# Stick-breaking key blocks taken two at a time in two-bank PSUM units, with the feed-forward on the two banks that remain

## The chip, the cores and the metric

The kernel runs on the 8 cores of one Trainium2 chip, the same program on each. Each core has its own engines: PE (TensorE, matmuls), ACT (ScalarE, functions), DVE (VectorE), POOL (GpSimd) and SP, which here only issues loads. An engine works off its own list in order and waits on semaphores for the others. PSUM, where matmuls write, has eight banks of 512 fp32 columns. The metric is the device time in microseconds of the slowest core.

## The reference, cut to what matters

One decoder layer over 4 sequences of 4096 tokens with 1024 features. Each core has 2048 tokens of one sequence and also computes keys and states for the 2048 before. The part that the change touches is the attention of 8 heads of 64:

```
log_beta = jax.nn.log_sigmoid(z)                    # z = q.k / sqrt(d)
log_one_minus = jnp.where(causal, jax.nn.log_sigmoid(-z), 0.0)
tail = lax.cumsum(log_one_minus, axis=3, reverse=True) - log_one_minus
w = jnp.where(causal, jnp.exp(log_beta + tail), 0.0)
return jnp.einsum('bhqk,bhkd->bhqd', w, vf)
```

A key's weight is its own beta times the product of (1 - beta) over all later keys up to the query. Behind it stand an output projection, a LayerNorm, and a feed-forward: gate and up (1024 to 2816), a causal convolution of width 3 on the gate, SiLU(gate) * up, down (2816 to 1024), and a second LayerNorm.

## The kernel before

The 4096 tokens are eight tiles of 512 (four blocks of 128). Every tile goes through `phase_A` (projections) and `phase_B` (gated linear attention); tile 3 has one block (15) of attention and output, and tiles 4 to 7 have all. `phase_C` is the attention, `phase_D` the output projection, `phase_E` gate/up and `phase_F` down. The attention of tiles 5, 6 and 7 is merged with the feed-forward of the tile before: both are generators, and `merge` takes a step of the one or the other so that their shares done stay equal (`nC` and `nEF` are the numbers of steps). So a merged stage has a gate/up half (24 of 72 feed-forward steps) and a down half (48). Tile 4's attention and the last feed-forward run alone. Barriers stand between the phases. Order on each engine is the order in which `op` is called; `op` adds waits by buffer names. Nearly all matmuls are recorded by the one helper line L245, activations by L251, DVE operations by L254, L258, L261 and L265.

Attention goes over (head, key block) in blocks of 128 keys by up to 512 queries, as a pipeline of three steps. `st1` makes the scores z (one matmul) and then, on ACT, exp and ln(1 + .), which is -log(1 - beta). `st2` makes the scores again in another bank, adds to them with the constant triangle `NEGUB` the sum over later keys within the block, and ACT's exp gives the weights `WT`. `st3` multiplies them with the values (`VA`, 65 columns, the last of which sums the weights), and DVE folds the result into `OACC`: the accumulated part is multiplied by 1 minus the sum of the new block's weights, then the new part is added. In a step of the generator stand `st1` of block t, `st2` of t-1 and `st3` of t-2. All three take their bank from a ring of four (`attn`, banks 0 to 3).

Gate/up takes one of 22 feature chunks per step: `s1` loads the weights and issues 8 gate and 8 up matmuls of 512 columns, `s2` on DVE copies both out of PSUM and does the convolution, `s3` is Silu on ACT and a product on POOL. The ring `ffn` has banks 4 to 7, so two chunks have banks of their own. Silu needs another function table on ACT than exp and ln, hence two table loads per chunk in a merged stage. Down (`phase_F`) makes two passes of two token blocks each, with four banks; each pass reads all 22 weight slices `WDR` (two slots), and at its end come two LayerNorms.

Of the kernel before, what the change touches and what calls it, by code (L numbers as in the profile page):

```python
# [6 lines left out]
F32 = mybir.dt.float32  # L7
# [140 lines left out]
def build_program(debug=None):  # L148
# [44 lines left out]
    MASKNEGB = sb("MASKNEGB", [P, P], BF16)  # L193
    MODP = sb("MODP", [P, 48], F32)
# [12 lines left out]
    ARENA_BYTES = 116 * 1024  # L207
# [24 lines left out]
    PB = [nc.alloc_psum_tensor(f"PB{i}", [P, 512], F32) for i in range(8)]  # L232
    PT = PB[7][:, :].bitcast(BF16)
    PTK = ("PB", 7)
    pools = {"gen": [0, 1, 2, 3, 4, 5, 6], "attn": [0, 1, 2, 3], "ffn": [4, 5, 6, 7]}
    pbi = {"gen": 0, "attn": 0, "ffn": 0}
# [40 lines left out]
    vcopy(MASKNEGB[:], CF[:, C_MASKNEG:C_MASKNEG + 128], ["CF"], ["MASKNEGB"])  # L277
    IDF = CF[:, C_ID:C_ID + 128]
# [98 lines left out]
    ES = [cv.take([P, 512], F32) for _ in range(2)]  # L377
    SQ8 = ES[0].rearrange("p (h d) -> p h d", h=8)
    SPB = [cv.take([P, 512], BF16) for _ in range(3)]
    WT = [cv.take([P, 512], BF16) for _ in range(3)]  # L380
# [202 lines left out]
    def phase_C(wt):  # L583
# [3 lines left out]
        blocks = [(h, kb) for h in range(8) for kb in range(qb_last + 1)]  # L587
        ctx = {}

        def prep(n):  # L590
            h, kb = blocks[n]
            gi = h // 2
            qa = max(kb, qb_first)
            lc0 = (qa - 4 * wt) * 128
            N = 512 - lc0
            c = dict(h=h, kb=kb, gi=gi, qa=qa, lc0=lc0, N=N, nq=N // 128, diag=kb >= qb_first,
                     kt=KT[:, gi, kb * 128:(kb + 1) * 128], qt=QT[:, h, lc0:512],
                     rd=[("KT", gi, kb // 4), "QT"], s2=n % 2, s3=n % 3)
            ctx[n] = c
            return c  # L600

        def st1(n):
            c = prep(n)
            N = c["N"]
            pz, bz = nb("attn")
            mm(pz[:, 0:N], c["kt"], c["qt"], True, not c["diag"], c["rd"], [bz])
            if c["diag"]:
                mm(pz[:, 0:128], IDB[:], MASKNEGB[:], False, True, ["IDB", "MASKNEGB"], [bz])
            act(ES[c["s2"]][:, 0:N], pz[:, 0:N], AF.Exp, [bz], [("ES", c["s2"])])
            act(SPB[c["s3"]][:, 0:N], ES[c["s2"]][:, 0:N], AF.Ln, [("ES", c["s2"])], [("SPB", c["s3"])], bias=1.0)  # L610

        def st2(n):
            c = ctx[n]
            N = c["N"]
            pc_, bc = nb("attn")
            mm(pc_[:, 0:N], c["kt"], c["qt"], True, False, c["rd"], [bc])
            if c["diag"]:
                mm(pc_[:, 0:128], IDB[:], MASKNEGB[:], False, False, ["IDB", "MASKNEGB"], [bc])
            mm(pc_[:, 0:N], NEGUB[:], SPB[c["s3"]][:, 0:N], False, True, ["NEGUB", ("SPB", c["s3"])], [bc])
            act(WT[c["s3"]][:, 0:N], pc_[:, 0:N], AF.Exp, [bc], [("WT", c["s3"])])  # L620
# [23 lines left out]
        nblk = len(blocks)  # L644
# [64 lines left out]
    def phase_E(wt):  # L709
# [57 lines left out]
    def phase_F(wt):  # L767
        for ps in range(2):
            banks = [[nb("ffn"), nb("ffn")] for _ in range(2)]
            for fc in range(NFC):  # L770
# [3 lines left out]
                for jb in range(2):  # L774
                    jq = ps * 2 + jb
                    for hf in range(2):
                        bank, bk = banks[jb][hf]
                        mm(bank[:, :], ACTT[:, fc, jq * 128:(jq + 1) * 128], WDR[s][:, hf * 512:(hf + 1) * 512],
                           fc == 0, fc == NFC - 1, [("ACTT", fc), ("WDR", s)], [bk])
                yield  # L780
            for jb in range(2):
                jq = ps * 2 + jb
                blk = 4 * wt + jq
                for hf in range(2):
                    bank, bk = banks[jb][hf]
                    vstt(U2[:, hf * 512:(hf + 1) * 512], X1[:, jq, hf * 512:(hf + 1) * 512], ALPHA, bank[:, :],
                         ALU.mult, ALU.add, [("X1", jq), bk], ["U2"])
                layer_norm(U2, "U2", LN2G[:], "LN2G", LN2B[:], "LN2B", U2, "U2")
                r0 = (blk - 16) * 128
                ld(out_d[r0:r0 + 128, :], U2, ["U2"], [("OUT", blk)], q="pool")  # L790
# [155 lines left out]
```

How the kernel before makes its waits and increments, by code:

```python
    def replay(self, ename, h):  # L139
        for waits, fn, inc in self.eng[ename]["insts"]:
            for n, v in waits:
                h.wait_ge(self.sems[n], v)
            if fn is not None:
                ins = fn(h)
                ins.then_inc(self.sems[inc[0]], inc[1])
```

## Time and profile before

| | us |
|---|---|
| median of 2 runs | 3874.44 (3873.32 to 3875.55) |
| the profiled execution | 3874.99 |
| its span on the slowest core (core 7) | 3873.1 |
| spans of the eight cores | 3853.3 to 3873.1 |
| PE busy | 2437.3 (63%) |
| DVE busy | 1983.0 (51%) |
| ACT busy | 1725.0 (45%) |

The shares of busy time are means over stages that differ. A row of stretches gives, for one stretch of the span, its length and the busy time of PE, PE's weight loads, DVE, ACT and POOL with the number of instructions, then the clock granted to PE as a share of full speed, the DMA engines' busy share and GB/s. A row of a timeline gives start, duration, engine, line, operation, operands, how many in a row (x), and in brackets the idle time before it and what ended that. Durations of matmuls overlap, since they are pipelined. A row of groups gives the count, the busy time, the mean of one in ns, and the idle time before them.

### The profile page before, as it was taken

What the parts mean: (1) busy time and instruction counts of PE and PEld (TensorE: products, weight loads), DVE (VectorE), ACT (ScalarE), POOL (GpSimd) and SP (SyncE); (2) the same over time, 40 slices, a digit from 0 to 9 for tenths busy, and PEclk for the clock granted to TensorE, in tenths of its full rate; (3) what the DMA queues carried; (4) which work ended last, traced back from release to release, by engine and by line L of the source; (5) the groups of instructions that cost most, each with busy time, mean ns of one, the idle gap of its engine ahead of it and who ended that gap; (6) DMA issues with size and microseconds to landing.
All of it is one profiled execution on the core that took longest, in us unless ns stands there. A gap on an engine that the chain in (4) does not pass through costs nothing.

```text
span 3873.1 us, 50433 instructions; the slowest of 8 cores (3853.3 to 3873.1 us)
## 1 busy us (share of the span) xinstructions
PE 2437.3 (63%) x12652; PEld 1125.5 (29%) x12652; DVE 1983.0 (51%) x4796; ACT 1725.0 (45%) x3460; POOL 192.0 (5%) x182
## 2 busy tenths in 40 slices
PE   4843342484767547777754777777456777784673
PEld 0322221353422224333222423333124332231221
DVE  0132333343455554675665467655554775655662
ACT  0000000180189701779860167888302889894010
POOL 1002200000000000110000001000000110000010
PEclk8865665655799867889886778899767889997797
DMA  9438843203200012211112211011121110111233
GB/s 196 144 128 104 114 115 119 87 2 120 61 1 1 28 50 61 72 55 39 58 44 74 61 60 55 30 48 53 52 75 56 50 50 28 44 45 55 71 101 100
DMA packets 191142, 262.07 MB, mean 68 GB/s; under 512 B 90498, under 2 KB 90643, under 8 KB 190227
## 3 DMA queue, kind: packets, MB, share of 16 engines
q1 hardware_dynamic: 110468, 215.31, 18.2%
q0 software_dynamic: 74064, 26.25, 5.7%
q10 hardware_dynamic: 6336, 17.30, 1.4%
q8 instruction: 118, 1.93, 0.2%
q14 instruction: 156, 1.28, 0.1%
HBM read 260.42 MB, written 34.11 MB: 76 GB/s over the span
## 4 chain that ended last, share of the span: by engine, by line
PE 37%; ACT 18%; DVE 17%; DMA 13%; issue 12%; DVEq 1%; ACTq 1%; POOL 0%; SPq 0%; POOLq 0%
PE PB L245 36%; ACT ARENA L251 15%; DVE ARENA L258 6%; DVE ARENA L254 4%; ACT L251 2%; DMA wu_s<-w_ff_up 2%; DMA ARENA<-win_s 2%; DMA ARENA<-w_down 2%; DMA ARENA<-w_ada 2%; DVE ARENA L261 2%; DVE ARENA L265 2%; DMA ARENA<-wd_s 1%; DVE STAT L666 1%; DMA ARENA<-wout_s 1%; PE PB L248 1%
## 5 line engine op out<-in xcount | busy, mean ns | idle before, releaser
L245 PE MATMUL PB<-ARENA 128*128 128x512 bf16 (+4 forms) x5064 | 1077.9, 369 | 367.0 <-DVE ARENA L258 99.3
L251 ACT ACTIVATE ARENA<-PB 128x512 bf16<-128x512 f32 (+6 forms) x2067 | 986.3, 513 | 477.9 <-PE PB L245 371.9
L245 PE MATMUL PB<-ARENA,KT 128*128 128x512 bf16 (+2 forms) x1920 | 631.5, 369 | 227.0 <-ACT ARENA L251 133.7
L245 PEld LDWEIGHTS PB<-ARENA 128*128 128x128 bf16 (+2 forms) x5064 | 498.0, 106 | 865.0 <-issue 614.6
L251 ACT ACTIVATE ARENA<-ARENA 128x512 bf16<-128x512 f32 (+5 forms) x1080 | 613.7, 568 | 177.9 <-DVE HALO L265 84.4
L251 ACT ACT_TABLE_LOAD x146 | 187.3, 1283 | 879.0 <-PE PB L245 809.3
L245 PE MATMUL PB<-ARENA,NEGUB 128*128 128x512 bf16 (+1 forms) x960 | 358.6, 374 | 189.3 <-ACT ARENA L251 182.0
L258 DVE TENSOR_TENSOR ARENA<-ARENA,STAT 128x256 f32<-128x256 f32 (+3 forms) x802 | 344.0, 429 | 108.0 <-ACT STAT L251 24.2
L254 DVE TENSOR_SCALAR STAT<-PB 128x4 f32<-128x4 f32 (+3 forms) x920 | 147.9, 161 | 430.4 <-PE PB L245 426.8
L258 DVE TENSOR_TENSOR ARENA<-ARENA,PB 128x256 f32<-128x256 f32 (+2 forms) x768 | 317.1, 413 | 82.5 <-DVE ARENA L258 3.2
L245 PEld LDWEIGHTS PB<-ARENA,KT 128*128 128x128 bf16 x1920 | 189.1, 99 | 440.0 <-issue 377.3
L245 PE MATMUL PB<-VA,ARENA 128*128 128x65 bf16 x3264 | 268.0, 199 | 61.2 <-ACT ARENA L251 8.9
L265 DVE COPY ARENA<-PB 128x512 f32<-128x512 f32 (+5 forms) x249 | 140.5, 565 | 309.6 <-PE PB L245 264.6
L251 ACT ACTIVATE STAT<-STAT 128x1 f32<-128x1 f32 (+2 forms) x134 | 27.7, 206 | 594.7 <-DVE STAT L668 420.1
L248 PE MATMUL PB<-CF,ARENA 128*128 128x128 f32 x392 | 91.6, 416 | 283.5 <-DVE ARENA L258 123.4
L245 PEld LDWEIGHTS PB<-VA,ARENA 128*128 128x128 bf16 x3264 | 181.4, 100 | 292.5 <-issue 267.5
L261 DVE SCALAR_TENSOR_TENSOR ARENA<-ARENA,SMALL 128x512 f32<-128x512 f32 (+1 forms) x184 | 196.2, 1066 | 51.8 <-DMA ARENA<-w_out 32.8
L245 PEld LDWEIGHTS PB<-ARENA,NEGUB 128*128 128x128 bf16 x960 | 95.1, 99 | 413.6 <-issue 387.1
L254 DVE TENSOR_SCALAR ARENA<-PB,MODP 128x128 bf16<-128x128 f32 x392 | 158.6, 410 | 90.2 <-PE PB L248 45.5
L258 DVE TENSOR_TENSOR ARENA<-ARENA 128x256 bf16<-128x256 f32 (+2 forms) x171 | 96.3, 579 | 181.9 <-ACT STAT L251 84.8
L258 POOL TENSOR_TENSOR ARENA<-ARENA 128x512 bf16<-128x512 f32 x88 | 106.2, 1207 | 1161.6 <-DVE ARENA L254 505.6
L248 PEld LDWEIGHTS PB<-CF,ARENA 128*128 128x128 f32 x392 | 76.2, 220 | 300.7 <-issue 300.7
(61 smaller groups left out, 1206.7 us busy)
## 6 DMA issues: line engine op xcount, KB each, us to landing
ARENA<-wd_s SPq DMA_DIRECT2D x176, 256.0 KB, 2.6
ARENA<-wg_s SPq DMA_DIRECT2D x110, 256.0 KB, 2.6
ARENA<-win_s SPq DMA_DIRECT2D x50, 512.0 KB, 3.8
ARENA<-xw SPq DMA_DIRECT2D x49, 512.0 KB, 3.6
ARENA<-w_ada SPq DMA_DIRECT2D x12, 2048.0 KB, 13.2
ARENA<-wu_s SPq DMA_DIRECT2D x88, 256.0 KB, 2.6
ARENA<-win_s SPq DMA_DIRECT2D x78, 256.0 KB, 3.1
ARENA<-w_down ACTq DMA_DIRECT2D x22, 512.0 KB, 3.7
```

Source lines behind the costliest of these rows:

```text
L245: return S.op("pe", lambda e: e.matmul(out, lhsT=lhsT, rhs=rhs, start=start, stop=stop), reads, writes)
L248: return S.op("pe", lambda e: e.transpose(out=out, in_=in_, identity=ident), reads, writes)
L251: return S.op("act", lambda e: e.activation(out=out, in_=in_, func=func, bias=bias, scale=scale), reads, writes)
L254: return S.op(eng, lambda e: e.tensor_scalar(out=out, in0=in0, scalar1=s1, scalar2=s2, op0=op0, op1=op1), reads, writes)
L258: return S.op(eng, lambda e: e.tensor_tensor(out=out, in0=in0, in1=in1, op=op), reads, writes)
L261: return S.op(eng, lambda e: e.scalar_tensor_tensor(out=out, in0=in0, scalar=scalar, in1=in1, op0=op0, op1=op1), reads, writes)
L265: return S.op(eng, lambda e: e.tensor_copy(out=out, in_=in_), reads, writes)
L666: S.op("dve", lambda e, hf=hf: e.bn_stats(out=STAT[:, 32 + 6 * hf:38 + 6 * hf], in_=Ut[:, hf * 512:(hf + 1) * 512]), [uk], [("BN", hf)])
```

## The change

Key blocks below the diagonal are taken in pairs. PSUM is allocated as four two-bank tensors `PP0` to `PP3`. A unit's scores for both blocks go to `PP0` and its weights to `PP1`; exp, ln and exp are each one ACT instruction over 2 x 512 columns. Within a pair the earlier block's weights also need the whole later block's sum, for which a matmul with an all -1 matrix `NEGONESB` is added. Value matmuls of both blocks accumulate in one bank (ring `po`, banks 4 and 5), so DVE folds once per pair. Diagonal blocks stay single units, in the same two-bank tensors. The feed-forward keeps banks 6 and 7: one chunk of gate/up at a time, with `s2` of the chunk before put ahead of `s1`, and down in four passes of one token block, each reading all 22 slices. `ES2` is one buffer instead of two, the buffers of ln and of the weights two pairs instead of three blocks.

```diff
-    pools = {"gen": [0, 1, 2, 3, 4, 5, 6], "attn": [0, 1, 2, 3], "ffn": [4, 5, 6, 7]}
+    PZ2, PC2 = PP[0], PP[1]
+    pools = {"gen": [0, 1, 2, 3, 4, 5, 6], "po": [4, 5], "ffn": [6, 7]}
...
-        blocks = [(h, kb) for h in range(8) for kb in range(qb_last + 1)]
+        units = []
+        for h in range(8):
+            kb = 0
+            while kb <= qb_last:
+                if kb + 1 < qb_first:
+                    units.append((h, [kb, kb + 1]))
+                    kb += 2
+                else:
+                    units.append((h, [kb]))
+                    kb += 1
...
+            for bi in range(nbk):
+                mm(PZ2[:, bi * 512:bi * 512 + N], c["kts"][bi], c["qt"], True, not c["diag"], c["rds"][bi], [("PB", bi)])
...
+            act(ES2[:, 0:nbk, 0:N], pzv, AF.Exp, pk, ["ES2"])
+            act(SP2[c["s"]][:, 0:nbk, 0:N], ES2[:, 0:nbk, 0:N], AF.Ln, ["ES2"], [("SP2", c["s"])], bias=1.0)
...
+                mm(dst, NEGUB[:], SP2[s][:, bi, 0:N], False, last, ["NEGUB", ("SP2", s)], [bk])
+                if nbk == 2 and bi == 0:
+                    mm(dst, NEGONESB[:], SP2[s][:, 1, 0:N], False, True, ["NEGONESB", ("SP2", s)], [bk])
...
+            act(WT2[s][:, 0:nbk, 0:N], pcv, AF.Exp, pk, [("WT2", s)])
...
+                for bi in range(nbk):
+                    mm(po[:, qi * 65:(qi + 1) * 65], WT2[s][:, bi, qi * 128:(qi + 1) * 128], VA[:, kbs[bi], h, :],
+                       bi == 0, bi == nbk - 1, [("WT2", s), ("VA", kbs[bi]), "VA1"], [bo])
...
+            if 0 <= i - 1 < NFC:
+                s2(i - 1)
             if i < NFC:
                 s1(i)
-            if 0 <= i - 1 < NFC:
-                s2(i - 1)
...
-        for ps in range(2):
-            banks = [[nb("ffn"), nb("ffn")] for _ in range(2)]
+        for jq in range(4):
+            banks = [nb("ffn"), nb("ffn")]
             for fc in range(NFC):
...
-            nC = 8 * (4 * wt + 4) + 2
-            nEF = NFC + 2 + 2 * (NFC + 2)
+            nC = 8 * (2 * wt + 4) + 2
+            nEF = NFC + 2 + 4 * (NFC // 2 + 1)
```

PE in a gate/up step of the merged stage of tile 5, before (`PB<-ARENA,KT` scores, `NEGUB` the sum, `VA` the value matmuls, `PB<-ARENA` gate and up):

```order
L245 MATMUL PB2<-ARENA,KT 128x512
L245 MATMUL PB2<-ARENA,NEGUB 128x512
L245 MATMUL PB3<-VA,ARENA 128x65 x4
L245 MATMUL PB6<-ARENA 128x512 x8
L245 MATMUL PB7<-ARENA 128x512 x8
L245 MATMUL PB0<-ARENA,KT 128x512
L245 MATMUL PB1<-ARENA,KT 128x512
```

Of four banks each block takes three in turn, and the bursts alternate between banks 4, 5 and 6, 7. PE at such a step after, with two pairs in it:

```order
L248 MATMUL PP0<-ARENA,KT 128x512 x2
L248 MATMUL PP1<-ARENA,KT 128x512
L248 MATMUL PP1<-ARENA,NEGUB 128x512
L248 MATMUL PP1<-ARENA,NEGONESB 128x512
L248 MATMUL PP1<-ARENA,KT 128x512
L248 MATMUL PP1<-ARENA,NEGUB 128x512
L248 MATMUL PP2<-VA,ARENA 128x65 x8
L248 MATMUL PP3<-ARENA 128x512 x16
L248 MATMUL PP0<-ARENA,KT 128x512 x2
```

Now each burst writes `PP3`, scores always go to `PP0` and weights to `PP1`, and a pair has one matmul more than its two blocks had.

DVE around such a step, before (`STAT<-PB` and the two lines after it fold a block; `COPY`, `CAST` take gate and up out of PSUM):

```order
L254 TENSOR_SCALAR STAT<-PB3 128x4
L258 TENSOR_TENSOR ARENA<-ARENA,STAT 128x4x64
L258 TENSOR_TENSOR ARENA<-ARENA,PB3 128x4x64
L265 COPY ARENA<-PB4 128x512
L265 CAST ARENA<-PB5 128x512
```

The copy frees banks that the burst after the next one writes. DVE there after:

```order
L257 TENSOR_SCALAR STAT<-PP2 128x4
L261 TENSOR_TENSOR ARENA<-ARENA,STAT 128x4x64
L261 TENSOR_TENSOR ARENA<-ARENA,PP2 128x4x64
L268 COPY ARENA<-PP3 128x512
L268 CAST ARENA<-PP3 128x512
```

DVE's own order around a step is the same; what moved is that the copy is of the chunk whose two banks the next burst writes, and that it is emitted ahead of that burst.

SP issues 88 loads of down weights (`wd_s`, 256 KB each) per feed-forward of tiles 4 to 7 where it issued 44.

## Rows read from the trace of the kernel before

**Rows 1.** Busy time by stretch: tile 3's, tile 4's attention, merged halves, lone feed-forward.
```profile
768.00:886.00 118.00, 93.42 (x528) 53.83 (x528) 60.04 (x262) 91.58 (x388) 0.00 (x0) 0.50 0.01 2
1073.00:1347.00 274.00, 190.35 (x1133) 69.28 (x1133) 155.94 (x472) 242.81 (x486) 0.00 (x0) 0.96 0.00 1
1552.60:1767.00 214.40, 165.78 (x783) 67.36 (x784) 147.58 (x326) 165.44 (x249) 25.22 (x21) 0.87 0.19 57
1767.00:2018.00 251.00, 184.84 (x1106) 75.64 (x1104) 147.97 (x413) 205.62 (x402) 2.84 (x4) 0.91 0.17 51
2239.00:2475.00 236.00, 184.91 (x859) 73.53 (x858) 157.44 (x357) 182.35 (x281) 25.27 (x21) 0.83 0.18 52
2475.00:2760.00 285.00, 210.48 (x1255) 84.67 (x1253) 168.94 (x475) 240.86 (x467) 2.88 (x5) 0.93 0.15 45
2983.00:3221.00 238.00, 186.11 (x929) 75.13 (x929) 168.06 (x389) 199.20 (x312) 26.39 (x21) 0.87 0.17 52
3221.00:3542.00 321.00, 237.79 (x1407) 94.41 (x1406) 190.23 (x540) 275.65 (x531) 2.81 (x4) 0.93 0.13 40
3641.00:3747.00 106.00, 81.36 (x354) 33.81 (x354) 90.25 (x148) 14.29 (x22) 23.56 (x20) 0.97 0.39 115
3747.00:3873.00 126.00, 56.16 (x174) 15.95 (x174) 29.22 (x43) 3.80 (x11) 4.50 (x6) 0.76 0.34 104
```

**Rows 2.** Groups by form: ACT's ln, exp, exp of 512 columns, ln of 128.
```profile
L251 ACT ACTIVATE ARENA<-ARENA 128x512 bf16<-128x512 f32 x736 | 464.8, 631 | 68.7 <-ACT ARENA L251 1.5
L251 ACT ACTIVATE ARENA<-PB 128x512 f32<-128x512 f32 x736 | 436.0, 592 | 78.2 <-PE PB L245 76.3
L251 ACT ACTIVATE ARENA<-PB 128x512 bf16<-128x512 f32 x736 | 426.9, 580 | 0.0
...
L251 ACT ACTIVATE ARENA<-ARENA 128x128 bf16<-128x128 f32 x160 | 49.8, 311 | 15.3 <-ACT ARENA L251 0.7
```

**Rows 3.** Timeline, ACT, down half of tile 5: two Ln in a row.
```profile
1850.89 0.63 ACT L251 ACTIVATE ARENA<-ARENA 128x512 bf16<-128x512 f32 x1
...
1852.59 0.63 ACT L251 ACTIVATE ARENA<-ARENA 128x512 bf16<-128x512 f32 x1
```

**Rows 4.** Timeline, ACT, one gate/up step of tile 5: table loads and Silu.
```profile
1612.77 1.28 ACT L251 ACT_TABLE_LOAD   x1 [1.35 <-PE PB L245]
...
1617.59 1.28 ACT L251 ACT_TABLE_LOAD   x1
1618.88 0.63 ACT L251 ACTIVATE ARENA<-ARENA 128x512 f32<-128x512 f32 x1
1621.85 1.28 ACT L251 ACT_TABLE_LOAD   x1 [2.33 <-PE PB L245]
```

**Rows 5.** Timeline, PE: value matmuls and bursts, tile 5, then lone feed-forward.
```profile
1616.02 0.28 PE L245 MATMUL PB<-VA,ARENA 128*128 128x65 bf16 x4
1616.25 5.30 PE L245 MATMUL PB<-ARENA 128*128 128x512 bf16 x16
...
3671.65 3.61 PE L245 MATMUL PB<-ARENA 128*128 128x512 bf16 x16 [1.10 <-DVE ARENA L265]
```

**Rows 6.** Timeline, DVE, same step: fold of a block, copy of the gate.
```profile
1616.42 0.16 DVE L254 TENSOR_SCALAR STAT<-PB 128x4 f32<-128x4 f32 x1 [1.04 <-PE PB L245]
...
1617.55 0.68 DVE L265 COPY ARENA<-PB 128x512 f32<-128x512 f32 x1
```

**Rows 7.** Timeline, ACT, down half of tile 5: a LayerNorm.
```profile
1878.29 0.50 ACT L251 ACTIVATE STAT<-STAT 128x1 f32<-128x1 f32 x2 [3.33 <-DVE STAT L668]
...
1884.64 0.60 ACT L251 ACTIVATE ARENA<-PB 128x512 f32<-128x512 f32 x1 [2.46 <-PE PB L245]
```

**Rows 8.** Timeline, lone down part: one slot's matmuls, last LayerNorm.
```profile
3776.62 1.02 PE L245 MATMUL PB<-ARENA 128*128 128x512 bf16 x4 [1.32 <-DMA ARENA<-wd_s]
...
3780.49 1.02 PE L245 MATMUL PB<-ARENA 128*128 128x512 bf16 x4 [1.34 <-DMA ARENA<-wd_s]
...
3859.08 0.69 DVE L261 SCALAR_TENSOR_TENSOR ARENA<-ARENA,PB 128x512 f32<-128x512 f32 x1 [3.55 <-DMA out<-ARENA]
```

More of the change, by code:

```diff
@@ L193, in build_program @@
     MASKNEGB = sb("MASKNEGB", [P, P], BF16)
+    NEGONESB = sb("NEGONESB", [P, P], BF16)
     MODP = sb("MODP", [P, 48], F32)
@@ L376, in build_program @@
     base2 = cv.off
[L377 to L380, printed above, removed]
+    ES2 = cv.take([P, 2, 512], F32)
+    SQ8 = ES2[:, 0, :].rearrange("p (h d) -> p h d", h=8)
+    SP2 = [cv.take([P, 2, 512], BF16) for _ in range(2)]
+    WT2 = [cv.take([P, 2, 512], BF16) for _ in range(2)]
     OACC = cv.take([P, 4, 8, 64], F32)
@@ L603, in st1 @@
             c = prep(n)
[L604 to L610, printed above, removed]
+            N, nbk = c["N"], c["nb"]
@@ L612, in st2 @@
         def st2(n):
             c = ctx[n]
[L614 to L620, printed above, removed]
+            N, nbk, s = c["N"], c["nb"], c["s"]
@@ new lines, in st2 @@
+            for bi in range(nbk):
+                bk = ("PB", 2 + bi)
+                dst = PC2[:, bi * 512:bi * 512 + N]
+                mm(dst, c["kts"][bi], c["qt"], True, False, c["rds"][bi], [bk])
+                if c["diag"]:
+                    mm(PC2[:, 0:128], IDB[:], MASKNEGB[:], False, False, ["IDB", "MASKNEGB"], [bk])
+                last = not (nbk == 2 and bi == 0)
+                mm(dst, NEGUB[:], SP2[s][:, bi, 0:N], False, last, ["NEGUB", ("SP2", s)], [bk])
+                if nbk == 2 and bi == 0:
+                    mm(dst, NEGONESB[:], SP2[s][:, 1, 0:N], False, True, ["NEGONESB", ("SP2", s)], [bk])
@@ L642, in st3 @@
                     vtt(oa, oa, po3[:, :, 0:64], ALU.add, [("OACC", h), bo], [("OACC", h)])
-        nblk = len(blocks)
+        nblk = len(units)
         for t in range(nblk + 2):
@@ L654, in phase_C @@
         for jq in jqs:
-            vtt(SQ8, OACC[:, jq], OACC[:, jq], ALU.mult, [("OACC", h) for h in range(8)], [("ES", 0)])
-            S.op("dve", lambda e: e.reduce_sum(out=STAT[:, 24:32], in_=SQ8, axis=AX.X), [("ES", 0)], ["SS8"])
+            vtt(SQ8, OACC[:, jq], OACC[:, jq], ALU.mult, [("OACC", h) for h in range(8)], ["ES2"])
+            S.op("dve", lambda e: e.reduce_sum(out=STAT[:, 24:32], in_=SQ8, axis=AX.X), ["ES2"], ["SS8"])
             vts(STAT[:, 24:32], STAT[:, 24:32], 1.0 / 64.0, RMS_EPS, ALU.mult, ALU.add, ["SS8"], ["SS8"])
@@ L773, in phase_F @@
                 ld(WDR[s], WD_S[fc], [("WD_S", fc)], [("WDR", s)])
[L774 to L783, printed above, removed]
-                for hf in range(2):
[L785 to L790, printed above, removed]
-                yield
+                for hf in range(2):
+                    bank, bk = banks[hf]
+                    mm(bank[:, :], ACTT[:, fc, jq * 128:(jq + 1) * 128], WDR[s][:, hf * 512:(hf + 1) * 512],
+                       fc == 0, fc == NFC - 1, [("ACTT", fc), ("WDR", s)], [bk])
+                if fc % 2 == 1:
+                    yield
+            blk = 4 * wt + jq
+            for hf in range(2):
+                bank, bk = banks[hf]
+                vstt(U2[:, hf * 512:(hf + 1) * 512], X1[:, jq, hf * 512:(hf + 1) * 512], ALPHA, bank[:, :],
+                     ALU.mult, ALU.add, [("X1", jq), bk], ["U2"])
+            layer_norm(U2, "U2", LN2G[:], "LN2G", LN2B[:], "LN2B", U2, "U2")
+            r0 = (blk - 16) * 128
+            ld(out_d[r0:r0 + 128, :], U2, ["U2"], [("OUT", blk)], q="pool")
+            yield
     def phase_EF(wt):
```

35 lines of the change are left out of this document (21 added, 14 removed).

## The prediction

> **What bounds the kernel now.** I read the busy time by stage first, because the page's shares (PE 63%, ACT 45%) average over stages with different limits [rows 1]. The change touches the attention of tile 3, of tile 4, the three merged stages (attention of tiles 5, 6, 7 beside the feed-forward of the tile before) and the lone feed-forward at the end. The projections, GLA and the output projection keep their code and their banks.
>
> Tile 4's attention runs alone: ACT is busy 243 of 274 us [rows 1]. In steady state two Ln begin 1.70 us apart [rows 3], which is the whole ACT work of one 512-query block (exp, Ln, exp; 592, 631, 580 ns each, overlapping [rows 2]). So ACT is the bound there, and a shorter ACT chain shortens the stage.
>
> In a merged stage the gate/up half and the down half differ. In the first, ACT is busy 165 of 214, 182 of 236 and 199 of 238 us [rows 1]. The timeline of one step tells why [rows 4]: from one exp table load (1612.77) to the next (1621.85) are 9.08 us and two blocks; ACT finishes its Silu at 1619.5 and waits 2.33 us for PE. PE meanwhile has run its value matmuls, and right behind them the 16 gate/up matmuls, 5.30 us long here [rows 5]. Elsewhere the same 16 take 3.61 us, when the clock is at its full level [rows 5]. Taking 1.7 us per block and the fast burst, the step is 9.08 - 1.69 = 7.4 = 4.0 + 1.70 x 2; I use 4.0 + 1.70 n for n blocks. With 24 steps and 2.69, 3.14, 3.58 blocks per step (nC/nEF of the code) this gives some 200, 218 and 236 us against 214, 236 and 238, so about 30% of the bursts were slow ones.
>
> In the down half ACT is busy 206 of 251, 241 of 285, 276 of 321 us [rows 1]: nearly ACT-bound, with losses at the four LayerNorms, where ACT waits 3.33 us for DVE's statistics and 2.46 us for a PSUM bank [rows 7].
>
> **The change part by part.**
>
> *Wider ACT instructions.* A column costs (631 - 311)/384 = 0.833 ns [rows 2]. A pair therefore needs 1.70 + 3 x 512 x 0.000833 = 2.98 us of ACT instead of 3.40: 0.42 us saved per pair where ACT is the bound. Tile 4 has 8 x 8 pairs: -27 us. PE's work for a pair is two score matmuls, five for the weights (one added) and eight narrow ones, about 7 x 0.226 + 0.35 = 1.9 us at full clock (0.226 is 3.61/16 [rows 5]). With one score unit and one weight unit instead of a ring of four banks, the weights of t-1 can start only when the exp of t-2 has ended, and the next scores come last: about 2.3 us after the unit began on ACT, so 0.7 us are left of 2.98. The diagonal blocks, short on ACT, lose that cover; 0.6 us per head, an estimate, gives 5 us back. Tile 4: **-22 us** (-27 to -10).
>
> The Trainium skill's Perfetto Trace Analysis (Optimizing Scalar/DVE Operations) puts ScalarE's cost per instruction at about 93 ns on SBUF and 51 on PSUM. By it a pair would save only 51 + 93 + 51 = 195 ns, and the sum below would stand some 57 us higher, 14 of it in tile 4 and 43 in the down halves. The spacing of 1.70 less 1.28 of streaming holds the waits between the dependent instructions too, so I keep 0.42.
>
> *Tile 3* (128 queries, clock 0.50, 118 us [rows 1], some 4 of them its end): 0.89 us per block. 56 pairs could save up to 0.42 each (-24), or PE at half clock sets the pace with nine matmuls where eight stood (+12). I take **-12**.
>
> *Gate/up halves.* Two things change at once. The feed-forward has two banks instead of four, so a burst waits for DVE's copy of the burst before; the reordering puts that copy just ahead of the burst in program order. And DVE is in order: ahead of the copy stands the evacuation of the unit whose value matmuls PE has just issued. Now follow a step with two pairs, from the scores that open it: table load 1.30, exp 1.02 and hand-over 0.09, the weights' exp 0.96 after the Ln began, itself 1.01 (4.38); only then is the weight unit free, so after 0.14 five matmuls 1.13, value matmuls 0.45 (6.1); evacuation 1.13 from its first instruction to the copy and 0.1 before it, copy 0.68 and 0.15 (8.2) [rows 6]; burst 3.61, scores 0.65: **12.4 us**. Before, four blocks cost 4.0 + 6.8 = 10.8. A step with one pair: matmuls and value matmuls 1.6, evacuation 1.25, copy 0.8, burst 3.61, scores 0.6: 7.8 against 7.4. Pair and single 10.7, two singles 9.7, one single 7.0, by the same chain with shorter terms. The program order holds, in tile 5: 8, 8, 2, 2, 2 of these five; in tile 6: 11, 4, 4, 2, 1; in tile 7: 15, 0, 5, 2, 0. With the two last steps (no burst, 7 to 8.5 us each) that is 230, 253, 276; with 30% slow bursts (1.69 us each) 241, 264, 287. Against 214, 236, 238: +27, +28, +49, **+104 us** (+70 if every burst is fast, +183 if every one is slow).
>
> The same page (Optimizing Tensor Performance, Matmuls) says that independent matmul groups should rotate through PSUM banks, so that the evacuation of one overlaps the next group. No row of before shows a single-banked burst; the rule speaks against this part, and the chain above is what it would cost here.
>
> *Down halves.* 48 steps with 54, 65, 76 pairs and 22 singles (1.36 us each: tile 4's 274 less 128 x 1.70 and about 13 for the norms at its end, over 32): 191, 224, 256 us of ACT. To it come four LayerNorm waits of 3.3 us (13; the second wait, for a bank, goes, since two units of 3 us now pass before a value bank is needed again), 0.18 us per step because four down matmuls (0.9 us) exceed PE's 0.7 us of slack (9), waits for the down weights in steps with one unit, since two loads must land between two steps (15, 8, 4, estimates), and 9 us that the same account leaves unexplained before. 237, 263, 291 against 251, 285, 321: **-66 us** (-90 to -35).
>
> *Lone feed-forward.* Gate/up there runs at 4.7 us a step with DVE busy 90 of 106 us [rows 1]; DVE's copies still come 4.7 us apart, and the single banks are free 1 us after each copy: 0. The down part reads every weight slice for one block of tokens instead of two: 88 loads, not 44. Two slots give 3.87 us from a slot's matmuls to its next [rows 8], of which 1.02 are matmuls; with two of them (0.6, at half clock 1.0) 3.45 to 3.85 us, so 1.73 to 1.93 a load; I take 1.87, as PE is nearly idle. 4 x 22 x 1.87 = 164, three changes of pass 3, last LayerNorm and store 14 (3859.08 to the end [rows 8]): 181 against 126: **+55** (+43 to +61). In the merged stages the same extra loads lie under attention, at a DMA share of 0.13 to 0.19.
>
> Sum: -22 - 12 + 104 - 66 + 55 = **+59 us** on the profiled execution's 3874.99 us (span 3873.1, 1.9 around it), which stands 0.55 us from the median 3874.44: **3934 us**.
>
> **The rivals.**
> - *The single banks don't bite in the gate/up halves.* If DVE gets to the copy while PE still runs the value matmuls, a step with two pairs is 4.0 + 2 x 2.98 = 10.0, and all three halves come out near +10. Then -22 - 12 + 10 - 80 + 50 = -54: 3821. Against it: copy and burst share the pair of banks, and the evacuation ahead of the copy waits for the value matmuls. 0.2.
> - *ACT stays the bound everywhere.* This would need the burst to end before Silu and its table loads do, that is within 3.2 us of the last exp; then 352 pairs save 0.42 us, -148 + 55: 3782, faster by 2.4%. The burst alone is 3.61. 0.08.
> - *The clock falls in the gaps.* If the gaps of 1.5 and 2 us that a two-pair step opens on PE keep the clock at its lower level, every burst takes 5.30 us and pairs run PE-bound: +183, -35, +61, -12, -5: 4066, slower. Against it: the clock is 0.83 to 0.93 in stages that have such gaps already, 0.96 in tile 4 [rows 1]. It decides from about half of the bursts slow. 0.22.
>
> **How the numbers follow.** Forecast 0.5, rivals 0.2, 0.08, 0.22. A measurement of this kernel tells about 2%, 77 us. The forecast's own range, +10 to +110, lies two thirds below +77. So faster 0.08, same 0.2 + 0.33 and a little of the third rival, 0.55, slower 0.37. The range 3840 to 4015 leaves out the second rival and the far half of the third.
>
> **What the profile after would show.** Exp over 128x1024 at about 1.02 us and Ln at 1.06, 2.98 us apart in tile 4; tile 4 near 252 us. In the gate/up halves PE's first gate matmul released by DVE's copy, 2 us after the last value matmul, and 241, 264, 287 us. In the down halves no ACT wait for a bank behind a LayerNorm. In the lone down part PE waits for the down weights alone, and the part takes about 181 us. I am wrong if the gate matmuls wait for nothing, if wide ACT instructions cost more per column than narrow ones, or if the down halves, with two loads per step, wait for the weights.

## The result, and the profile after

The changed kernel takes 4013.0 us (median of 11 runs, 4003.9 to 4104.9) where the kernel before took 3881.4 beside it (10 runs): ratio 1.034, 95% interval 1.030 to 1.039, so 3.4% slower. The profiled execution has a span of 4003.1 us on its slowest core, 130 more than before.

Busy time by stretch on that core, columns as in [rows 1]: tile 3's and tile 4's attention, then gate/up and down half of the three merged stages, then the lone feed-forward's two parts.

```profile
770.00:861.00 91.00, 68.17 (x582) 50.01 (x583) 28.84 (x132) 76.65 (x215) 0.00 (x0) 0.50 0.01 2
1050.00:1305.00 255.00, 155.00 (x1200) 70.73 (x1200) 91.63 (x280) 226.55 (x296) 0.00 (x0) 0.94 0.00 1
1514.00:1764.00 250.00, 172.21 (x855) 75.51 (x856) 120.86 (x254) 168.30 (x181) 26.86 (x22) 0.85 0.16 47
1764.00:2010.00 246.00, 168.03 (x1113) 75.87 (x1110) 92.25 (x247) 178.52 (x229) 1.68 (x3) 0.93 0.32 99
2233.00:2512.00 279.00, 188.24 (x930) 81.50 (x931) 127.43 (x269) 184.20 (x196) 30.80 (x22) 0.84 0.15 43
2512.00:2782.00 270.00, 186.52 (x1277) 84.71 (x1275) 103.50 (x281) 209.51 (x262) 1.66 (x3) 0.94 0.28 90
3007.00:3317.00 310.00, 204.82 (x999) 88.09 (x1000) 132.69 (x284) 198.36 (x210) 30.96 (x22) 0.82 0.13 38
3317.00:3611.00 294.00, 206.49 (x1451) 94.63 (x1448) 114.22 (x313) 242.05 (x296) 1.99 (x4) 0.94 0.26 83
3708.00:3816.00 108.00, 81.15 (x353) 33.36 (x353) 90.87 (x151) 14.51 (x22) 23.73 (x21) 0.97 0.38 113
3816.00:4003.00 187.00, 87.64 (x175) 12.27 (x175) 28.55 (x42) 3.54 (x10) 4.35 (x6) 0.50 0.46 132
```

ACT is busy less in the down halves and in tile 4, as meant, yet in the gate/up halves it now idles for 82, 95 and 112 us; and the lone down part runs at half clock throughout.

To compare kernels I cut every trace at the same events: tiles 3 and 4 from the first to the last score matmul; a gate/up half from the first burst to the first down matmul, the down half from there to the last output store; the lone down part from the last copy of an up chunk to the end. All in us, from the profiled executions; the last two columns are of the whole kernel. The medians are over all executions, while the ratios leave out executions that fell behind with the cores of one die at a lower granted clock; only for the run with both edits does it matter much here, with 3845.7 us over all six and 3792.5 over the two that count.

| kernel | tile 3 | tile 4 | gate/up halves | down halves | lone down | median | ratio to before |
|---|---|---|---|---|---|---|---|
| before | 106.1 | 261.5 | 218, 240, 244: 702 | 244, 277, 313: 834 | 125 | 3881.4 | 1 |
| after | 90.7 | 240.0 | 250, 278, 310: 838 | 247, 270, 293: 810 | 187 | 4013.0 | 1.034 |
| difference | -15 | -21.5 | +136 | -24 | +62 | | |

The sum, +137, is within 7 us of the difference of the spans; the rest lies in the phases around.

The step of the gate/up half in the trace after, tile 7, PE, DVE and ACT in order of time:

```profile
3219.13 0.38 PE L248 MATMUL PP<-ARENA,KT 128*128 128x512 bf16 x1 [1.63 <-ACT ARENA L254]
...
3220.26 0.65 PE L248 MATMUL PP<-VA,ARENA 128*128 128x65 bf16 x8
...
3221.02 0.16 DVE L257 TENSOR_SCALAR STAT<-PP 128x4 f32<-128x4 f32 x1 [3.87 <-PE PP L248]
...
3222.15 0.69 DVE L268 COPY ARENA<-PP 128x512 f32<-128x512 f32 x1
...
3222.98 5.56 PE L248 MATMUL PP<-ARENA 128*128 128x512 bf16 x16 [2.07 <-DVE ARENA L268]
...
3228.90 1.28 ACT L254 ACT_TABLE_LOAD   x1 [5.37 <-PE PP L248]
...
3234.68 6.53 PE L248 MATMUL PP<-ARENA 128*128 128x512 bf16 x16 [2.09 <-DVE ARENA L268]
```

This is the forecast chain: PE waits for the weights' bank (1.63), issues the value matmuls (3220.26), DVE's fold (3221.02) and copy (3222.15) follow, the burst starts 2.07 us after PE had nothing else, and ACT waits 5.37 us for the scores behind it (2.33 in [rows 4]). One thing is worse than forecast: the bursts take 5.56 and 6.53 us, where the longest I reckoned with was 5.30 [rows 5]. The waits of the same half, in sum (us in total, times, longest):

```profile
ACT L254 <- PE PP L248: 89.1, 20, 6.9
...
PE PP L248 <- DVE ARENA L268: 41.1, 21, 2.4
```

Every burst waits about 2 us for the copy. ACT waited 19.4 us in this half before, and 89.1 now.

ACT itself did what was forecast. Two Ln in a row in tile 4:

```profile
1099.56 1.06 ACT L254 ACTIVATE ARENA<-ARENA 128x1024 bf16<-128x1024 f32 x1
...
1102.54 1.06 ACT L254 ACTIVATE ARENA<-ARENA 128x1024 bf16<-128x1024 f32 x1
```

2.98 us per pair against 2 x 1.70 [rows 3].

In the down half of tile 5, PE and then ACT:

```profile
1861.78 1.20 PE L248 MATMUL PP<-ARENA 128*128 128x512 bf16 x4 [1.95 <-DMA ARENA<-wd_s]
...
1863.56 1.02 ACT L254 ACTIVATE ARENA<-PP 128x1024 f32<-128x1024 f32 x1 [2.99 <-PE PP L248]
```

PE stands 1.95 us at a down weight that hasn't landed, the scores behind it come late, and ACT waits 2.99 us. In all PE waits 18.9 us for these loads in tile 5's down half, 10.7 in tile 6's and 1.3 in tile 7's. In the lone down part the loads are all there is:

```profile
3855.32 1.01 PE L248 MATMUL PP<-ARENA 128*128 128x512 bf16 x2 [2.19 <-DMA ARENA<-wd_s]
3857.33 1.01 PE L248 MATMUL PP<-ARENA 128*128 128x512 bf16 x2 [1.00 <-DMA ARENA<-wd_s]
```

Two matmuls per load, at half clock, PE waiting before each.

### The profile page after: what moved, and what is told of

Read it like the earlier page. It is cut to its first block, busy times and chain, and to the rows that moved or that the text cites. A ratio compares the mean times of both kernels' runs of the same rounds, so it can differ in the third digit from the quotient of the medians.

```text
span 4003.1 us, 45512 instructions; the slowest of 8 cores (3988.3 to 4003.1 us)
## 1 busy us (share of the span) xinstructions
PE 2359.7 (59%) x13060; PEld 1147.1 (29%) x13060; DVE 1601.6 (40%) x3629; ACT 1610.5 (40%) x2236; POOL 200.7 (5%) x182
## 4 chain that ended last, share of the span: by engine, by line
PE 41%; DMA 17%; DVE 15%; ACT 14%; issue 11%; DVEq 1%; ACTq 0%; POOL 0%; SPq 0%; POOLq 0%
PE PP L248 40%; ACT ARENA L254 11%; DMA ARENA<-wd_s 5%; DVE ARENA L261 5%; DVE ARENA L257 4%; DMA wu_s<-w_ff_up 2%; DVE ARENA L268 2%; ACT L254 2%; DMA ARENA<-w_down 2%; DMA ARENA<-w_ada 2%; DMA ARENA<-win_s 2%; DMA ARENA<-wout_s 1%; DVE ARENA L264 1%; DVE STAT L689 1%; PE PP L251 1%
## 5 line engine op out<-in xcount | busy, mean ns | idle before, releaser
L248 PE MATMUL PP<-ARENA 128*128 128x512 bf16 (+4 forms) x5064 | 1128.4, 377 | 561.3 <-DVE ARENA L268 182.7
L254 ACT ACTIVATE ARENA<-PP 128x1024 f32<-128x1024 f32 (+3 forms) x1251 | 902.9, 745 | 554.8 <-PE PP L248 442.9
L248 PE MATMUL PP<-ARENA,KT 128*128 128x512 bf16 (+2 forms) x1920 | 629.7, 374 | 485.5 <-ACT ARENA L254 448.7
L248 PEld LDWEIGHTS PP<-ARENA 128*128 128x128 bf16 (+2 forms) x5064 | 492.5, 106 | 1122.0 <-issue 901.5
L254 ACT ACTIVATE ARENA<-ARENA 128x1024 bf16<-128x1024 f32 (+6 forms) x672 | 529.1, 787 | 139.4 <-DVE HALO L268 84.3
L248 PEld LDWEIGHTS PP<-ARENA,KT 128*128 128x128 bf16 x1920 | 179.9, 103 | 774.6 <-issue 686.1
L248 PE MATMUL PP<-ARENA,NEGUB 128*128 128x512 bf16 (+1 forms) x960 | 368.5, 384 | 0.0
L248 PEld LDWEIGHTS PP<-VA,ARENA 128*128 128x128 bf16 x3264 | 183.9, 104 | 106.5 <-issue 31.1
L248 PE MATMUL PP<-VA,ARENA 128*128 128x65 bf16 x3264 | 206.2, 202 | 6.6 <-DVE STAT L257 5.5
L261 DVE TENSOR_TENSOR ARENA<-ARENA,PP 128x256 f32<-128x256 f32 (+2 forms) x416 | 168.8, 406 | 43.7 <-DVE ARENA L261 0.5
```

The lines of the kernel that those rows point to most:

```text
L248: return S.op("pe", lambda e: e.matmul(out, lhsT=lhsT, rhs=rhs, start=start, stop=stop), reads, writes)
L254: return S.op("act", lambda e: e.activation(out=out, in_=in_, func=func, bias=bias, scale=scale), reads, writes)
L261: return S.op(eng, lambda e: e.tensor_tensor(out=out, in0=in0, in1=in1, op=op), reads, writes)
```

## The experiments

The theory to test: the feed-forward on two banks makes each burst wait for DVE's copy, which stands behind the fold of the unit just issued; that wait, not the pairs, costs the gate/up halves their time, and the four passes cost the lone part. The main rivals: the pairs' own single score and weight units fill the step whatever the banks; or it is the clock. The table gives what the twelve kernels took (cut as above); the runs stand under it.

| run | tile 4 | gate/up halves | down halves | lone down | median | ratio (95%) |
|---|---|---|---|---|---|---|
| copy behind its burst | 240.5 | 207, 217, 238: 661 | 249, 270, 295: 813 | 186 | 3842.5 | 0.987 (0.983 to 0.991) |
| lone down in two passes | 239.6 | 249, 280, 327: 857 | 250, 279, 303: 831 | 131 | 3979.4 | 1.025 (1.020 to 1.029) |
| both of these | 240.1 | 207, 222, 242: 671 | 250, 274, 294: 817 | 130 | 3845.7 (3792.5) | 0.976 (0.972 to 0.980) |
| filled gaps | 240.0 | 239, 266, 297: 801 | 251, 273, 309: 833 | 185 | 3981.0 | 1.024 (1.020 to 1.027) |
| pairs in tiles 3, 4 only | 240.0 | 220, 239, 244: 703 | 244, 276, 312: 831 | 129 | 3835.0 | 0.989 (0.988 to 0.991) |
| feed-forward part alone | as before | 283, 304, 322: 908 | 252, 281, 313: 846 | 183 | 4153.6 | 1.072 (1.070 to 1.074) |
| three banks, copy ahead | 252.2 | 211, 232, 250: 693 | 252, 271, 297: 820 | 184 | 3877.8 | 1.001 (0.998 to 1.003) |
| copy behind, lone in one pass | 240.2 | 211, 222, 237: 670 | 250, 271, 296: 816 | 74 | 3718.0 | 0.960 (0.958 to 0.961) |
| four weight slots | 239.5 | 256, 277, 311: 844 | 223, 257, 290: 770 | 116 | 3900.5 | 1.003 (1.000 to 1.006) |
| single blocks, copy behind | as before | 230, 253, 266: 749 | 255, 279, 312: 846 | 186 | 4025.8 | 1.033 (1.026 to 1.039) |
| copy behind, three banks, slots, one pass | 240.1 | 213, 231, 245: 688 | 219, 256, 291: 766 | 74 | 3706.8 | 0.954 (0.951 to 0.957) |
| the same with two banks | 239.9 | 207, 219, 233: 658 | 219, 256, 291: 766 | 74 | 3671.5 | 0.946 (0.943 to 0.949) |

### The copy behind its own burst

```diff
-            if 0 <= i - 2 < NFC:
-                s3(i - 2)
             if 0 <= i - 1 < NFC:
-                s2(i - 1)
+                s3(i - 1)
             if i < NFC:
                 s1(i)
+                s2(i)
```

> The changed kernel, with DVE's copies of a gate/up chunk emitted right behind its own burst, so that they stand in DVE's list ahead of the fold of the next unit and no longer behind the fold of the last one. If the wait of the burst for that copy (2.07 us in each of some 62 merged steps of the changed kernel, 121 us by its list of waits) is what lengthens the gate/up halves, the waits for the copy go and the three halves lose 110 to 135 us together; with it the time falls to 3880 to 3905, at par with before. If the slow bursts (5 to 6.5 us instead of 3.61) come from that gap too, another 40 to 70 us go and it is 3810 to 3865, faster than before. If the single weight unit holds the step, PE only waits elsewhere, and no more than 40 us go (3970 or more).

Two banks, pairs and four passes stay; only Silu (`s3`) moves along, one step earlier, and its share is not separated. The gate/up halves fall from 838 to 661 us, 41 below the kernel before, and the kernel is 1.3% faster than before. That is the second of the three expectations: of the 177 us, 121 are the waits for the copy, which are gone, and 46 are shorter bursts (what the 66 bursts took beyond 3.61 us each falls from 70 to 24 us in sum). A step in tile 7:

```profile
3052.59 0.41 PE L248 MATMUL PP<-VA,ARENA 128*128 128x65 bf16 x8
...
3052.84 3.62 PE L248 MATMUL PP<-ARENA 128*128 128x512 bf16 x16
...
3054.83 0.69 DVE L268 COPY ARENA<-PP 128x512 f32<-128x512 f32 x1 [0.48 <-PE PP L248]
...
3057.02 1.28 ACT L254 ACT_TABLE_LOAD   x1 [0.73 <-PE PP L248]
```

The burst follows the value matmuls at once, at full clock; DVE copies the gate half while the up half is still being computed, and the banks are free long before the next burst. ACT waits 0.73 us instead of 5.37. A two-pair step takes 10.03 us where nothing else delays it, and 11.0 in the mean of the three halves (13.7 after). Of 66 bursts 51 are under 4.2 us. So two banks are enough, if the copy isn't queued behind a fold that waits for the matmuls just ahead of the burst.

### The lone down part in two passes, and both edits

In the last feed-forward alone, down is done as before the change, in two passes over four banks:

```diff
-            yield from phase_F(wt)
+            yield from (phase_F2(wt) if wt == 7 else phase_F(wt))
```

> The changed kernel with the down part of the last, lone feed-forward as before: two passes, four banks, 44 loads of down weights. If the loads at the end cost what the two profiles say (184 against 126 us), this gives 58 us back: about 3955. If the lone part is slower because PE's clock is at its lower level there (0.50 granted after, 0.76 before), the two passes bring the clock back too, within the same 58 us; less than 40 us would mean that something else at the end is slower.

> Both edits: copies right behind their burst, and two passes in the lone down part. If the two costs are independent the gains add: 3750 to 3845 with fast bursts, 3820 to 3850 without, so 1 to 3% faster than before; if the weight unit holds the gate/up step, 3910 or more.

The lone down part goes from 187 to 131 and 130 us, so the two further passes cost some 56 us there. The whole kernels say the same. With the edit alone the median falls by only 34 us, but the cores differ: on cores 0 to 3, at a granted clock of 0.78 to 0.79, the spans of the profiled execution are 55 us below those after (medians 3939.0 and 3993.6). The 857 us of gate/up in the table are core 7's, at 0.76; the median of the eight cores is 837, as after. With both edits the 3792.5 us are 50 below the first run, and the ratio falls from 0.987 to 0.976.

### The gaps filled

```diff
             if i < NFC:
+                if wt < 7:
+                    for _ in range(6):
+                        mm(PB[0], IDB[:], QT[:, 0, :], True, True, ["IDB", "QT"], [("PB", 0)])
                 s1(i)
```

Six matmuls whose result nobody reads, into the score bank, in the 2 us in which PE waits for the copy. They themselves wait for the exp that still reads that bank (1.49 us in the step below), so part of the gap stays.

> The changed kernel with six idle matmuls of 512 columns, written into the score bank and never read, ahead of each gate/up burst in the merged stages, while PE waits for the copy. If the bursts are slow because PE stood idle before them, most bursts come back to about 3.6 us and the three halves lose 60 to 100 us (about 3920 to 3950). If the bursts are slow for another reason, or the gap earlier in the step sets the clock, they stay at 5 to 6.5 us and the time stays at 4013 or rises by up to 30 us, because a step with one pair has less than 1.3 us to fill.

PE's timeline in tile 5, the six and the burst:

```profile
1607.12 1.46 PE L248 MATMUL PP<-ARENA,IDB 128*128 128x512 bf16 x6 [1.49 <-ACT ARENA L254]
1608.41 3.62 PE L248 MATMUL PP<-ARENA 128*128 128x512 bf16 x16
```

In tiles 5 and 6, 40 of 44 bursts now take under 4.2 us (20 of 44 after), and although PE does more work the halves are 11, 12 and 13 us shorter. In tile 7 the cores differ. On the profiled core, at a granted clock of 0.82, and on one other, 14 of 22 bursts take over 4.2 us, mostly 4.4; on the six others at most one does (0.92 on core 0). By the median of the eight cores the three halves take 788 us, 49 less than after (837). So the gaps do lower the clock, and filling them gives back 37 us on this core and 49 by the median. The steps stay long: two pairs with a burst of 3.61 us still mostly take 12.3 to 13.5 (10.0 in the first experiment). The chain is the larger part, the clock the smaller. The 309 us of tile 7's down half, which has no fill, are not its cost: two cores took 309 and 310 us, the six others 291 to 297 (292 to 297 after).

### Pairs where the attention runs alone

Tiles 3 and 4 keep the pairs; the merged stages take `phase_C` of before, and the feed-forward has four banks again.

```diff
-            merge(phase_C(wt), phase_EF(wt - 1), nC, nEF)
+            merge(phase_C1(wt), phase_EF(wt - 1), nC, nEF)
```

> Pairs only where the attention runs alone (tiles 3 and 4); merged stages and feed-forward as before the change, with four banks. If wide ACT instructions pay where ACT is the bound, and nothing else of the pairs reaches the other stages: tile 4's stage near 255 us (277 before), tile 3's attention 10 to 20 us shorter, every other stage within 5 us of before: some 3842 us, ratio 0.991 (0.988 to 0.995). Rival, that the pairs' single score and weight units cost as much as they save: both stages within 5 us of before, ratio 1.000.

Tile 4 takes 240.0 us as after, the merged stages are within 4 us of before, and the kernel gains 1.1%. The pairs as such pay, and tiles 3 and 4 give what the whole change gave there.

### The feed-forward part alone

Attention by single blocks everywhere; two banks, copy ahead of the burst and four passes as in the change.

> The other half of the change alone: attention by single blocks in a ring of four banks as before, feed-forward on two banks with the copy ahead of the burst and down in four passes. Theory A, that the burst's wait for the copy behind the fold costs the gate/up halves their time whatever the attention does: some 2 us a step, the three halves 221, 243, 246 before become about 260, 285, 290, the lone down part 184 for 126, the down halves 0 to 30 us longer for the double loads: 4060 to 4100 us, ratio 1.05 to 1.06, worse than the whole change. Theory B, that the long chain of two wide units is what fills the step and the bank wait is only where it shows: the halves stay within 10 us each of before, only the lone part and the loads cost: 3940 to 3980, ratio 1.02 to 1.03.

The waits in tile 7's gate/up half:

```profile
ACT L254 <- PE PP L248: 93.2, 20, 5.8
...
PE PP L248 <- DVE ARENA L268: 43.2, 21, 2.1
```

The same 2 us per burst and the same wait of ACT as with pairs. The gate/up halves rise by 206 us, more than in the whole change and more than expected (some 125), and the kernel is 7.2% slower. So the loss is that of the feed-forward, and the pairs win part of it back; the rival that the two wide units fill the step falls. Of 66 bursts 62 take over 4.2 us, at a granted clock of 0.77 to 0.79: the clock makes the chain's cost larger here too.

### Three banks for the feed-forward, one for the values

```diff
-    pools = {"gen": [0, 1, 2, 3, 4, 5, 6], "po": [4, 5], "ffn": [6, 7]}
+    pools = {"gen": [0, 1, 2, 3, 4, 5, 6], "po": [4], "ffn": [5, 6, 7]}
```

> The change with three banks for the feed-forward and one for the value matmuls, order as in the change. If the bank wait is the loss (theory A), only the 8 up matmuls of a burst now wait for the first of the two copies, the 8 gate matmuls (1.8 us) run under it: up to 1.8 us less in each of 66 steps, halves some 215, 245, 275 for 251, 282, 314, total 3890 to 3930, ratio 1.003 to 1.015. Rival: with one value bank the value matmuls wait for the fold before, which stands behind DVE's copies and convolution (about 4 us), and give half or more of it back: 3950 to 4010, ratio 1.02 to 1.035.

PE in tile 6, value matmuls and burst:

```profile
2303.77 0.22 PE L248 MATMUL PP<-VA,ARENA 128*128 128x65 bf16 x2
2303.89 3.79 PE L248 MATMUL PP<-ARENA 128*128 128x512 bf16 x16
```

With the order of the change kept, the burst no longer waits: gate goes to the free bank, and when up needs the next one, its copy is done or nearly so: PE's waits for the copies fall from 121 to 13 us in sum. The halves fall to 693 us, 9 below before; a two-pair step takes 10.6 us at the shortest length that recurs, 11.2 in the mean. The order or one bank more removes the wait, either does. The price is in tile 4: 252.2 us, not 240.0, with one bank for the value matmuls, so more than half of the pairs' gain there.

### Four weight slots

```diff
+    WDS = [(WDR[0], ("WDR", 0)), (WDR[1], ("WDR", 1))] + [
+        (WGU[0][:, k].rearrange("p a b -> p (a b)"), ("WGU", 0, k)) for k in range(2)]
...
-                s = wd_i[0] % 2
+                wd, wk = WDS[wd_i[0] % 4]
```

> The change with four slots for the down weights, two of them in gate/up weight space that is idle then; the 352 loads stay. If what the doubled loads cost is the turn of two slots (a load can start only when the matmuls of the slot are done): tile 5's down half 247 to some 228 us, tile 6's 271 to 262, tile 7's within 4 of 293, the lone down part 184 to between 110 and 145 us (88 loads of 1.2 to 1.65 us), in all some 3910 to 3945 us, ratio 1.008 to 1.017. Rival, the transfers themselves: each load takes 1.9 us on its queue whatever the slots, the lone part stays within 10 us of 184, the halves within 5 us, ratio 1.03 to 1.04.

The lone down part, by stretch (DMA share and GB/s last), and PE's wait for the loads in tile 5's down half:

```profile
3786.00:3901.00 115.00, 62.01 (x175) 14.31 (x175) 28.34 (x41) 3.54 (x10) 4.14 (x6) 0.79 0.67 210
```

```profile
PE PP L248 <- DMA ARENA<-wd_s: 1.0, 1, 1.0
```

As expected by the first theory, and some 10 us below its range for the whole kernel: 223, 257 and 290 us for the down halves, 116 for the lone part. The loads move 210 GB/s instead of 132; it was the turn of two slots that held them, not the transfer. With two slots the same loads had cost 41 us more in the down halves and 71 more in the lone part.

### Single blocks with the copy behind

The feed-forward part alone, with the order of the first experiment.

> Attention by single blocks as before the change, feed-forward on two banks in four passes, but the copy emitted right behind its burst. Beside the sixth run (copy ahead of the burst, gate/up halves 282, 303, 322 us) it changes the order alone; beside the first (same order, pairs) it takes the pairs out alone. Theory: the order is what costs, not the number of banks: gate/up halves fall to within 15 us of 218, 240, 244 (908 in all to some 700), down halves stay near 846 in all, lone down part 184: some 3950 us, ratio 1.015 to 1.025; and the pairs are then worth 60 to 90 us in the merged stages (the first run has 661 and 813). Rival, two banks cost in either order: halves stay over 800 us in all, ratio over 1.045.

The order alone takes the gate/up halves from 908 to 749 us, 159 of the 206. The expectation of some 700 was missed, and with it the ratio of 1.015 to 1.025: 47 us stay, though no burst waits. The waits of tile 7's half name one that single blocks have and pairs don't:

```profile
ACT L254 <- PE PP L248: 34.3, 21, 3.1
PE PP L248 <- DVE STAT L257: 19.1, 19, 1.4
```

The copies, now waiting for the burst, hold up the folds behind them in DVE's queue, together with the convolution that follows them, and a fold's bank is one of the ring of four that the next scores need; pairs have value banks of their own. In the three halves score matmuls wait 52 us in this way, 3 us in the kernel before and not at all in the first run. Beside the first run (661 and 813) this one (749 and 846) also prices the pairs in the merged stages with all else equal: 121 us, where 60 to 90 were expected.

### Versions that beat both kernels

Copy behind the burst, and the lone down part in one pass over all eight banks with six weight slots and two output buffers:

```diff
+        for fc in range(NFC):
+            s = fc % len(wds)
+            ld(wds[s], WD_S[fc], [("WD_S", fc)], [("WDR", s)])
+            for jq in range(4):
+                for hf in range(2):
+                    b = 2 * jq + hf
+                    mm(PB[b][:, :], ACTT[:, fc, jq * 128:(jq + 1) * 128], wds[s][:, hf * 512:(hf + 1) * 512],
```

> The change with the copy of a chunk emitted right behind its own burst (as in the first run), and the lone down part in one pass over all eight banks with six weight slots and two output buffers: 22 loads for 88. Gate/up halves about 210, 220, 215 as measured there. Lone down part: 22 slices by 8 matmuls of 0.226 us are 40 us, four LayerNorms of 8 us behind them 32, the last store 5: near 80 us for 126 before and 184 after. Total about 3745 to 3800 us, ratio 0.965 to 0.98. Rival: the loads, all from one queue, bound the part at 1.9 us each whatever the slots, and the clock falls to half there, so 3.6 us per slice: 80 plus 37, near 120 us, and the total stays at the 0.976 of the two-pass version.

PE in the lone down part:

```profile
3647.09 36.82 PE L248 MATMUL PP<-ARENA 128*128 128x512 bf16 x169 [0.18 <-DVE ARENA L268]
```

169 matmuls without a gap, 0.22 us each; the part takes 74 us for 125 before, and the kernel is 4.0% faster than before, beyond the 0.965 expected at best. Then the four weight slots on top, first with a third bank for gate/up:

> The version of the eighth run with three banks for gate/up (the value matmuls have one there and two elsewhere) and four weight slots in the merged down halves. If bank and slot waits are still on the path: gate/up halves 670 us in all to 630 to 655, down halves 816 to 785 to 800, total 3665 to 3695 us, ratio 0.946 to 0.954. Rival: with the copy behind the burst ACT bounds the step, the third bank brings nothing and the one value bank costs some us: 3705 to 3725, ratio 0.956 to 0.961.

Only the slots gained (down halves 816 to 766); the gate/up halves with three banks are 688 us, not under 670. Without the third bank:

> The eighth run's version (copy behind the burst, two banks for gate/up, lone down part in one pass) with the four weight slots of the ninth in the merged down halves. If the third bank brought nothing in the version before this one and the slots did all of its gain: gate/up halves some 670 us in all (688 with three banks), down halves some 768 (816 in the eighth run), 3670 to 3695 us, ratio 0.947 to 0.953. Rival, that the third bank and the slots are each worth half: gate/up halves stay at 685 to 700, 3700 to 3715 us, ratio 0.954 to 0.957.

3671.5 us, 5.4% faster than before, gate/up halves 658. So the slots did all of the gain, and the third bank with the single value bank had cost some 30 us in these halves. The wait is that of the value matmuls for the fold, which still reads the one value bank. In tile 6 of the version with three banks:

```profile
ACT L254 <- PE PP L248: 32.1, 16, 4.6
...
PE PP L248 <- DVE ARENA L261: 5.7, 4, 1.6
```

Over the three halves that second wait is 15 us, and there is none with two banks; ACT's first wait falls from 92 to 63 us. The down half of tile 5 and the lone part of this version:

```profile
1730.00:1948.00 218.00, 156.79 (x1111) 73.04 (x1109) 92.07 (x248) 176.83 (x229) 1.68 (x3) 0.96 0.34 109
...
3594.00:3668.00 74.00, 36.69 (x170) 16.45 (x169) 28.33 (x42) 3.54 (x10) 4.40 (x6) 0.76 0.27 86
```

Tile 5's down half is 26 us shorter than before the change [rows 1], the lone part 51.

## Why the prediction was right in its mechanisms and wrong in its size

3934 us was forecast, +59; it became 4013, and by the profiles +130. A time within 2% of before was held likeliest (0.55); it came out slower, to which 0.37 was given, and 4013 lies only 2 us inside the range.

*ACT's wide instructions* were right. Exp, Ln and exp of 1024 columns take 1.02, 1.06 and 1.01 us, a pair 2.98; tile 4 gained 21.5 us (-22 forecast), tile 3 15 (-12). The 195 ns per pair that the Trainium skill's Perfetto Trace Analysis (Optimizing Scalar/DVE Operations) led to would have given tile 4 some 8 us; the spacing decides for 0.42.

*Gate/up halves* are the term that was mis-sized: +104 forecast, +136 measured. The cuts differ: my stretches of before ended 7 to 9 us ahead of the first down matmul [rows 1], so by the table's cuts the forecast 792 us stand against 702, +90, and the miss is 46. The mechanism was right, and shown by the runs: undoing the order alone takes 177 us away, a third bank 145, the feed-forward part without the pairs adds 206. The chain's length was right as well: the two two-pair steps that had fast matmuls throughout, the first of each half aside, took 12.29 us (12.4 forecast). The step that failed is "with 30% slow bursts (1.69 us each)". It puts 33 us on the 66 bursts; what they took beyond 3.61 us each is 70 us, so 37 of the 46. After, 35 of 66 took over 4.2 us, nine of them 6.3 to 6.6 where 5.30 was reckoned with. The short matmuls in the chain slow down too: the five for the weights took 0.42 us each instead of 0.22 in steps that took 13.5 us with a burst of 3.61. The mean two-pair step is 13.7 us, where 12.4 and the share of slow bursts make 12.9. Filling the gaps gave 37 us back.

The 30% was wrong for the kernel before already. I had it from a formula, and 24 steps of 4.0 + 1.70 n give 206, 224 and 242 us, not the 200, 218 and 236 printed. The bursts themselves could have been read. In tile 6 before:

```profile
2289.91 4.79 PE L245 MATMUL PB<-ARENA 128*128 128x512 bf16 x16
...
2300.12 4.80 PE L245 MATMUL PB<-ARENA 128*128 128x512 bf16 x16
...
2310.35 4.81 PE L245 MATMUL PB<-ARENA 128*128 128x512 bf16 x16
```

Before, 40 of 66 took over 4.2 us, and 55 us went beyond 3.61 in sum. So of the 37 us missed 22 were a misread start and 15 came with the change; slow bursts are a small part of the +136, and the chain with its waits for the copy (121 us) is the large one.

*Down halves*: -66 forecast, -24 measured; by the table's cuts 791 forecast, 810 measured, before 834, so -43 against -24. The loads were the reason: 27 us were put down for their waits, 41 is what the two slots cost, and without that cost the halves take 770 us, where the forecast without its 27 is 764. Behind a LayerNorm ACT's next wait for PE is 0.4 to 1.7 us, where it was 2.5 to 3.0 before, so the second wait went, as said. That the down halves would wait for the weights was named as a sign of being wrong, and they did, for 31 us in sum.

*Lone feed-forward*: gate/up 0, as forecast; down +62 against +55, 187 us against 181. A load took its 1.9 us, and PE ran at half clock.

*The rivals.* That single banks don't bite, and that ACT stays the bound everywhere, are refuted: ACT idles for 82 to 112 us in the gate/up halves. "The clock falls in the gaps" was put at 0.22, to decide from about half of the bursts slow. 35 of 66 were, but 40 of 66 already were before, so that sign can't tell the two apart. Its price, every burst at 5.30 us, was not reached: the mean is 4.68. The filled gaps (37 us) and the shorter bursts of the first run (46 us) show that the mechanism is real, at less than half of the 111 us that bursts of 5.30 would cost; that 4013 lies nearer to its 4066 than to 3934 proves little, since the down halves missed too.

The rule that I set beside the trace (the Trainium skill's Perfetto Trace Analysis, Optimizing Tensor Performance, Matmuls: rotate through PSUM banks) is borne out by the third bank, -145 us, with a limit that the first run shows: with the evacuation queued right behind its group, two banks give more than three did (661 against 693, and 658 against 688, though the third bank there is taken from the value matmuls).

## What to carry to other kernels

When a change takes banks or slots from one consumer to give another wider instructions, follow the consumer that lost them, step by step, through the queue of the engine that frees them: what stands ahead of the freeing instruction there is what costs, and its place in program order can be changed. With pairs that cost nothing that the waits show; with single blocks it held up the folds. Here the same two banks gave 838 or 661 us by the place of two copies. And reckon new gaps on PE twice: once for the wait, and once for the lower clock of the matmuls around it, and read how slow they are from their own durations, not from what a formula for the step leaves over. Doubled loads may need more slots: here bandwidth was not what held them.

## What the hardware showed that I had not expected

- A 256 KB load took 1.9 us per slot turn with two slots (132 GB/s) and 1.1 us with four (115 us less some 17 for the end, over 88 loads; 210 GB/s), from the same queue.
- A burst of 16 matmuls has not two lengths but a range: 3.61 us at full clock, mostly 4.3 to 5.3 in the slow ones of the kernel before, up to 6.6 after.
- Feeding PE useless matmuls in its gaps made the halves shorter by 37 us, although PE did more work.
